# Later expert choices for the second tile, resident gate weights, and another order of jobs in the second mixer of a two-layer transformer kernel

## The diff under test

- VectorE makes the choice for head h of the second tile in step h + 1 instead of step h. Scores are kept in four buffers instead of two, and the waits count by the order of choices.
- GpSimd loads the row of the feed-forward gate behind the gathers of step 0, no longer ahead of the phase's first gather; VectorE waits for it in step 9 instead of at the start.
- Block 6 (gate columns) of the GLA input weights leaves the ring: it is loaded once into a place of its own. The ring holds blocks 1, 2, 3 for the projections in the second phase, then 0, 1, 4, 2, 5, 3.
- The jobs of the second mixer follow that order.

```diff
-    stream("gla_pre", gla_w_in[0], GLA_IN, (1, 2, 3, 6))
-    stream("gla_in", gla_w_in[0], GLA_IN, (0, 6, 1, 2, 3, 4, 5))
+    stream("gla_pre", gla_w_in[0], GLA_IN, (1, 2, 3))
+    stream("gla_in", gla_w_in[0], GLA_IN, (0, 1, 4, 2, 5, 3))
...
+        def scores_of(r):
+
+            r %= SCORE_BUFS
+            return head_scores[:, r, :] if r < 2 else route_at(0, 2, 2 * N_KEYS)[:, r - 2, :]
...
+        def chosen_late(f, i):
+
+            return [(f, 1, i - 1)] if 1 <= i <= PEER_HEADS else []
...
             def gla_pieces(name, n, t, j, ks):
...
-                w = wait_weights(pe, name, n)
+                if n == 6:
+                    w = low_w
+                    pe.wait_ge(low_w_in, 16)
+                else:
+                    w = wait_weights(pe, name, n)
...
                 job(1, 1, 1)
                 gate_products(0, (2, 3))
+                job(4, 0, 0)
+                gate_products(1, (0, 1))
+                job(4, 1, 1)
+                gate_products(1, (2, 3))
                 job(2, 1, 0)
-                gate_products(1, (0, 1))
+                decay_sums(0, 0)
+                job(5, 0, 1)
+                decay_sums(0, 1)
+                job(5, 1, 0)
+                decay_sums(0, 2)
                 job(3, 1, 1)
-                gate_products(1, (2, 3))
-                job(4, 0, 0)
-                decay_sums(0, 0)
-                job(4, 1, 1)
-                decay_sums(0, 1)
-                job(5, 0, 0)
-                decay_sums(0, 2)
-                job(5, 1, 1)
                 decay_sums(0, 3)
...
                 elif (name, b) == ("gla_pre", 3):
+                    query_read(1, PEER_HEADS - 1)
+                    sp.dma_start(low_w, gla_w_in[0].rearrange("(k p) n -> p k n", p=P)[:, :, 6 * WBLK:GLA_IN]
+                                 ).then_inc(low_w_in, 16)
...
-                if r >= 2:
+                if r >= SCORE_BUFS:
 
-                    act.wait_ge(idx_ready, r - 1)
-                act.activation(head_scores[:, r % 2, :], bank[b][:, 0:2 * P], ACT.Copy).then_inc(bank_drained[b], 1)
+                    act.wait_ge(idx_ready, chosen_no[route_by_no[r - SCORE_BUFS]] + 1)
+                act.activation(scores_of(r), bank[b][:, 0:2 * P], ACT.Copy).then_inc(bank_drained[b], 1)
...
-                    pool.wait_ge(idx_ready, route_no[step_of(g)] + 1)
+                    pool.wait_ge(idx_ready, chosen_no[step_of(g)] + 1)
+                    if not prev and i == 1:
+                        pool.wait_ge(residual_ready, (LAT_TILES, TILES + LAT_TILES)[PHASES[f][0]])
+                        gate(PHASES[f][0], 5, 1 if f == 0 else 0)
...
-                pool.wait_ge(residual_ready, LAT_TILES)
-                gate(0, 5, 1)
                 experts(0, False, False)
...
-                pool.wait_ge(residual_ready, TILES + LAT_TILES)
-                gate(1, 5, 0)
                 experts(2, False, True)
...
-                if not prev:
-                    dve.wait_ge(gate_loads, (16 * 3, 16 * 5)[layer])
...
-                    ahead = routed_in(f, i)[0]
+                    ahead = chosen_late(f, i)
...
                         if i == 9 and k == 0:
+                            if not prev:
+                                dve.wait_ge(gate_loads, (16 * 3, 16 * 5)[layer])
                             add_y(f, 0)
```

More of the change, by code:

```diff
@@ L65 @@
 RING = 8
+SCORE_BUFS = 4
 DIAGS = 8
@@ L263, in build @@
         ctx_v = slot_at(9216, LAT_TILES, VD)
+        low_w = slot_at(11264, KC, 2 * RANK)
         gate_low = at(9216, TILES, 2 * RANK)
@@ L305, in build @@
         late_rows = sem("late_rows")
+        low_w_in = sem("low_w_in")
         lat_out_in = sem("lat_out_in")
@@ L474, in build @@
                     route_no[one] = len(route_no)
+        def chosen_late(f, i):
+            return [(f, 1, i - 1)] if 1 <= i <= PEER_HEADS else []
+        chosen_no = {}
+        for f in range(len(PHASES)):
+            if f != 1:
+                chosen_no[f, 0, 0] = len(chosen_no)
+            for i in range(PHASE_STEPS):
+                for one in routed_before(f, i) + chosen_late(f, i):
+                    chosen_no[one] = len(chosen_no)
+        route_by_no = {r: one for one, r in route_no.items()}
         def step_of(g):
@@ L772, in gla_pieces @@
                     mm.then_inc(bank_filled[j], 1)
-                    weights_done[name, n] = turn[name, n, t]
+                    if n < 6:
+                        weights_done[name, n] = turn[name, n, t]
             def pre_work(x):
@@ L1315, in gla_project @@
                 gate_lns(0)
-                gla_copy("gla_in", 2, 1)
+                gla_copy("gla_in", 4, 0)
                 gate_exps(1, (0, 1))
-                gla_copy("gla_in", 3, 1)
+                gla_copy("gla_in", 4, 1)
                 gate_exps(1, (2, 3))
                 gate_lns(1)
-                gla_copy("gla_in", 4, 0)
+                gla_copy("gla_in", 2, 1)
                 decay_exps(0, 0)
-                gla_copy("gla_in", 4, 1)
+                gla_copy("gla_in", 5, 0)
                 decay_exps(0, 1)
-                gla_copy("gla_in", 5, 0)
+                gla_copy("gla_in", 5, 1)
                 decay_exps(0, 2)
-                gla_copy("gla_in", 5, 1)
+                gla_copy("gla_in", 3, 1)
                 decay_exps(0, 3)
@@ L1375, in copy_scores @@
                 b = wait_bank(act, ("scores", r))
-                if r >= 2:
-                    act.wait_ge(idx_ready, r - 1)
-                act.activation(head_scores[:, r % 2, :], bank[b][:, 0:2 * P], ACT.Copy).then_inc(bank_drained[b], 1)
+                if r >= SCORE_BUFS:
+                    act.wait_ge(idx_ready, chosen_no[route_by_no[r - SCORE_BUFS]] + 1)
+                act.activation(scores_of(r), bank[b][:, 0:2 * P], ACT.Copy).then_inc(bank_drained[b], 1)
             def gate(g):
-                act.wait_ge(best_ready, route_no[step_of(g)] + 1)
+                act.wait_ge(best_ready, chosen_no[step_of(g)] + 1)
                 act.activation(gate_num[:, g % 2, :], best[:, g % KEPT, :], ACT.Exp, bias=neg_best[:, g:g + 1],
@@ L1997, in route_half @@
                 largest(top[:, half, :], top_at_u[:, half, :],
-                        head_scores[:, r % 2, half * N_KEYS:(half + 1) * N_KEYS], rest_scores[:, half, :])
+                        scores_of(r)[:, half * N_KEYS:(half + 1) * N_KEYS], rest_scores[:, half, :])
             def route_sums():
```

## What the kernel has to compute

```python
def peer_ffn(h, w_query, sub_keys, u, v):            # 8 heads, top 16
    q = (t @ w_query).reshape(n_tok, PEER_HEADS, 2, PEER_HALF)
    s = jnp.einsum('thpd,hpnd->thpn', q, sub_keys)
    s_top, i_top = lax.top_k(s, PEER_TOPK)
    cand_s = s_top[:, :, 0, :, None] + s_top[:, :, 1, None, :]
    ...
    best_s, best_pos = lax.top_k(cand_s, PEER_TOPK)
    experts = jnp.take_along_axis(cand_i, best_pos, axis=-1)
    gates = jax.nn.softmax(best_s, axis=-1)
    act = jax.nn.gelu(jnp.einsum('td,thkd->thk', tb, jnp.take(u, eb, axis=0)), approximate=False)
    out = jnp.einsum('thk,thkd->td', gb * act, jnp.take(v, eb, axis=0))

def gla_project(h, w_in, gate_w, gate_b):
    q, k, v, r, g_f, g_b = jnp.split(h @ w_in, GLA_SPLITS, axis=-1)   # widths 512 512 1024 1024 16 16
    log_decay = log_sigmoid(g @ gate_w[i] + gate_b[i]) / GLA_GATE_NORM
    ...
```

## Where the time went without the edit

| | before |
|---|---|
| time, median of 3 runs | 2763.8 us (2760.35 to 2765.85) |
| the profiled execution: its own time, its span | 2762.68 us, 2760.9 us |
| busy: TensorE, VectorE, ScalarE, GpSimd | 71%, 61%, 22%, 60% |
| mean DMA rate over the span | 340 GB/s |
| DMA rate in full stretches (1400 to 1450 us) | 409 GB/s |
| VectorE idle before the first dot product of the first phase, at 348.99 us | 3.30 us |
| VectorE idle before the first dot product of the third phase, at 2043.01 us | 3.88 us |
| u gathers issued (L1525), v gathers (L1534) | 768, 768 |

### Its profile

One profiled execution on the slowest core, in us unless ns is written; L12 is line 12 of the kernel. 1 busy time (PEld: TensorE's weight loads), 2 busy tenths in 40 slices (PEclk: granted clock), 3 DMA queues, 4 the chain that ended last, 5 costly groups with the idle time before them and its releaser, 6 DMA issues.

```text
span 2760.9 us, 28796 instructions
## 1 busy us (share of the span) xinstructions
PE 1961.3 (71%) x9697; PEld 759.1 (27%) x9697; DVE 1685.7 (61%) x4065; ACT 611.2 (22%) x1607; POOL 1660.9 (60%) x1601
## 2 busy tenths in 40 slices
PE   3988867888767766767577776788856676656565
PEld 0443433433221212323122122135432231111110
DVE  1156489898744557987756444335469878554443
ACT  0123222323221222221222112231121212211211
POOL 2000067777777777777777777400047777777774
PEclk8998979888777878887789786798787886657767
DMA  9167489999999999999999999741159999999997
GB/s 347 47 228 283 149 320 391 382 401 401 399 382 407 410 409 406 387 404 405 408 409 408 406 408 407 303 168 46 61 201 363 398 384 375 385 380 409 409 409 304
DMA packets 284848, 938.69 MB, mean 340 GB/s; under 512 B 29280, under 2 KB 53872, under 8 KB 283808
## 3 DMA queue, kind: packets, MB, share of 16 engines
q0 software_dynamic: 225520, 819.01, 75.7%
q1 hardware_dynamic: 59184, 117.84, 11.7%
HBM read 935.60 MB, written 1.15 MB: 339 GB/s over the span
## 4 chain that ended last, share of the span: by engine, by line
PE 27%; POOL 26%; DMA 21%; issue 13%; DVE 12%; ACT 1%; DVEq 0%; SPq 0%; POOLq 0%; ACTq 0%
POOL work L1534 14%; POOL work L1525 12%; DMA work<-in_peer_v,work 10%; DMA work<-in_peer_u,work 8%; PE bank L964 8%; PE bank L769 4%; DVE work L2089 4%; PE bank L928 3%; PE bank L601 3%; PE bank L544 2%; DMA wring<-in_ada_w 1%; PE bank L881 1%; PE bank L637 1%; DVE att_stat L1742 1%; DVE bank L2060 1%
## 5 line engine op out<-in xcount | busy, mean ns | idle before, releaser
L964 PE MATMUL bank<-work,diag 64*64 64x512 f32 x6144 | 1010.3, 758 | 636.7 <-DMA work<-in_peer_v,work 370.3
L2089 DVE CUSTOM_DVE_ANT_0 work<-work 128x1024 f32<-128x1024 f32 x768 | 935.3, 1225 | 611.0 <-DMA work<-in_peer_u,work 605.0
L1534 POOL DMA_INDIRECT work<-in_peer_v,work x768 | 815.0, 1061 | 263.7 <-issue 189.7
L1525 POOL DMA_INDIRECT work<-in_peer_u,work x768 | 802.7, 1045 | 244.7 <-issue 232.7
L964 PEld LDWEIGHTS bank<-work,diag 64*64 64x64 f32 x6144 | 208.3, 156 | 1295.0 <-DMA work<-in_peer_v,work 804.7
L1397 ACT ACTIVATE diag<-cst,mod_rows 128x64 f32<-128x64 f32 x768 | 216.7, 338 | 396.4 <-DVE mod_rows L2048 219.4
L928 PE MATMUL bank<-wring,work 128*128 128x256 f32 x768 | 217.7, 446 | 4.8 <-ACT work L1143 4.3
L928 PEld LDWEIGHTS bank<-wring,work 128*128 128x128 f32 x768 | 170.6, 228 | 89.6 <-issue 61.3
L769 PE MATMUL bank<-wring,work 128*128 128x512 f32 (+1 forms) x352 | 164.1, 607 | 12.8 <-DMA wring<-in_gla_w_in 6.1
L1506 POOL DMA_DIRECT2D mod_dram<-work x12 | 6.8, 568 | 263.4 <-DVEq L1650 184.1
L769 PEld LDWEIGHTS bank<-wring,work 128*128 128x128 f32 x352 | 66.7, 213 | 122.2 <-issue 107.4
(11 more groups left out here) (225 smaller groups left out, 1899.5 us busy)
## 6 DMA issues: line engine op xcount, KB each, us to landing
wring<-in_ada_w SPq DMA_DIRECT2D x24, 2048.0 KB, 10.5
wring<-in_peer_wq SPq DMA_DIRECT2D x24, 1024.0 KB, 14.3
wring<-in_gla_w_in SPq DMA_DIRECT2D x9, 2048.0 KB, 13.4
work<-in_peer_u,work POOLq DMA_INDIRECT x768, 8.2
work<-in_peer_v,work POOLq DMA_INDIRECT x768
wring<-in_attn_w_out SPq DMA_DIRECT2D x4, 2048.0 KB, 15.1
wring<-in_attn_w_in SPq DMA_DIRECT2D x3, 2048.0 KB, 13.7
wring<-in_gla_w_out SPq DMA_DIRECT2D x2, 2048.0 KB, 7.8
```

What stands on the lines that cost most here:

```text
L964: mm = pe.matmul(bank[2 * s + r][c0:c0 + HALF, :], diag[rows, n % DIAGS, :], v_rows[rows, n % RING, half * WBLK:(half + 1) * WBLK], start= ...
L1525: pool.indirect_dma_start(u_rows[:, n % RING, :], None, expert_u, bass.IndirectOffsetOnAxis(idx[:, g % KEPT, k:k + 1], 0)).then_inc(u_in[n ...
L1534: pool.indirect_dma_start(v_rows[:, n % RING, :], None, expert_v, bass.IndirectOffsetOnAxis(idx[:, g % KEPT, k:k + 1], 0)).then_inc(v_in[n ...
L2089: dve.tensor_tensor_reduce(u_rows[:, m % RING, :], u_rows[:, m % RING, :], ffn_in[:, tiles[i // PEER_HEADS], :], 1.0, 0.0, ALU.mult, ALU.a ...
```

## Timing with the edit

Run time stayed within half a per cent, down by 0.4%.

| | before | after |
|---|---|---|
| median (lowest to highest), 20 runs each | 2765.0 us (2754.7 to 2774.9) | 2751.3 us (2742.4 to 2771.5) |
| ratio of after to before, 95% interval | | 0.996 (0.9945 to 0.9975), about -11 us |
| the profiled execution: its time, its span | 2762.68, 2760.9 us | 2770.38, 2768.6 us |
| the ratio when measured once more, other runs | | 0.9948 (0.9928 to 0.9968), about -14 us |

The account below looks back on a forecast made before the run. DMA engines, nearly full at 408 to 410 GB/s, bound the expert phases, except for holes at openings. Third phase -13, first -12, second mixer -8, earlier block +4: -29 us; some given back, so 2737 us, range 2725 to 2752.

Parts of the forecast that it names:

- the openings: Starts of first and third phase: gate load behind step 0 removes VectorE's idle 3.3 and 3.9 us; third-phase gathers start 7 us earlier.
- the second mixer: Narrow block out of the ring, loaded a phase earlier: about 9 us less, counted 8; second phase pays net 3 to 4.
- The late choices: Step 0, first and third phase: the second choice costs VectorE about 9 us, which leaves the step.
- The hole of 7 us in step 1 of the third phase: Third phase, step 1: transfers at 340 GB/s against 409, waiting for VectorE, a hole of about 7 us.
- The moved choice: The choice taken out of step 0 comes back in step 8, where the DMA engines set the pace.
- The rival: Dense steps behind the openings give the head start back, the earlier block lands fully on the saturated phase: about 2768 us.

## Looking back

### Why the prediction missed

The kernel became 11 to 14 us faster where 27 were forecast. The direction held, and so did the openings and the second mixer in the main. One term of the sum was mis-sized, the choices moved out of step 0, and it makes up nearly all of the miss: work was taken off VectorE, but the rows that VectorE needs next could not come sooner.

**The late choices: 18 us were counted, 3.6 to 7 came.** The forecast took the 9 us that a choice costs on VectorE (8.5 in the trace) as the time that step 0 would lose, in the first phase and in the third. With the late choices as the only change the kernel took 2761.1 us against 2766.3 (ratio 0.9987, -3.6 us, interval -7 to 0); taken out of the full change they cost 7.1 us (2761.0 against 2753.9). The cause is the next bound, which lay close by. In the third phase the transfers of step 0 were already as good as full before the change, 404 GB/s where full stretches have 409, and GpSimd issued each gather of it 0.30 us behind the last, without another wait. The step in the trace of before, from its first dot product to the next step's (stretch, its length, busy us of TensorE, weight loads, VectorE, ScalarE, GpSimd, clock, DMA share, GB/s):

```profile
2043.00:2080.30 37.30, 9.74 (x39) 7.15 (x37) 35.92 (x103) 5.26 (x10) 27.89 (x26) 0.66 1.03 404
```

After the change the step ran at 402 GB/s, VectorE waited 6.4 us in it for u rows (7.0 in the second profile) where it had waited for none inside the step, and it took 34.5 and 35.1 us instead of 37.3. The transfers were no faster than before, so the 2 to 3 us that it did lose came from the rows already gathered ahead of VectorE. That the gathers hold it there is shown by the kernel with its dot products over half of the columns: VectorE had another 8.5 us less to do in this step, waited 15.6 us for u rows, and the step took 35.3 us at 402 GB/s. In the first phase there was more room, 351 GB/s before the change, and step 0 fell from 46.0 to 39.7 and 43.0 us:

```profile
349.00:395.00 46.00, 25.38 (x90) 15.74 (x89) 43.91 (x132) 10.45 (x26) 30.27 (x27) 0.68 0.92 351
```

There a part of the freed time went to waits of VectorE for the attention work on TensorE, 3.1 us in one profile of after and 6.4 us in the other.

Step 0 of the two phases together became 8.3 us shorter with the late choices alone, and 7.1 and 11.0 us shorter by them in the full change. Of this 3.6 and 7.1 us reached the end of the kernel; no stage shows where the rest went.

**The hole of 7 us in step 1 of the third phase, which the forecast also named, was not there to be filled.** Transfers did run at 340 GB/s there, waiting for VectorE as the forecast said, but VectorE had 38.9 us of work in those 42. That work didn't change, and the step took 37.6 us instead of 38.1.

**The moved choice shows no cost in step 8.** The forecast said so. Across all profiles with full dot products steps 7 and 8 of the first phase scatter from 88.1 to 95.8 us, and not by whether they hold the choice.

**The openings: right, but for 2 us.** The idle time before the first dot product was forecast to go, 3.3 and 3.9 us, 7.2 in all. With the gate load moved and nothing else, the kernel took 2759.3 us against 2766.3 (ratio 0.9976, -6.6 us), and the openings are shorter by 3.3 and 3.9 us. That gathers start 10 us ahead of the first dot product gives no more than this: eight fill the ring, and the ninth waits for a buffer. In the first phase 2.1 of the 3.3 us came back in step 0 as waits of VectorE for the attention work on TensorE (48.1 us instead of 46.0), both with the gate load moved alone and in the full change without the late choices.

**The second mixer: right.** A win of 8 and a toll of 3 to 4 us in the second phase were forecast. The projections took 82.0 to 82.8 us instead of 90.1 to 91.5, and the second phase 666.2 to 667.0 instead of 662.1 to 662.9. The toll is one step, 4.8 us longer at the same 406 GB/s while the 2 MB weight block that is now loaded there comes in. This part alone measured -3 us, with an interval that includes zero; that it is a win rests on the stages.

The three parts measured alone add up to -3.6 - 6.6 - 3.0 = -13.2 us, close to the whole of 11 to 14. Each has an interval of some 4 us or more to either side, so whether one part is worth more beside another isn't shown.

**The rival** was that the dense steps behind the openings give the head start back, as the freed time of VectorE only moves the wait to the rings' buffers; the time would have been 2768 us. Its time was wrong and its mechanism half right. Behind step 0 nothing is given back: steps 1 to 6 of the first phase took 267.6 to 269.3 us in every profile with full dot products, with or without a head start. But in step 0 itself most of VectorE's freed time did turn into waiting, in the third phase 6.4 to 7.0 us for rows, and this is what the sum left out.

**What stays open.** One profiled execution of the kernel after spent 224.9 us in steps 10 to 14 of the third phase, seven other profiles (an execution of the same kernel among them) 204.6 to 206.6. That alone explains why this execution is 20 us slow. In it the v gathers (L1563; L1554 are the u gathers, L2117 the dot products) take longer to issue, 1.25 us on average in these steps instead of 1.01, and 80 of them make 19 us. Here GpSimd and VectorE of that execution, then of the kernel's other one:

```profile
2606.52 0.93 POOL L1554 DMA_INDIRECT work<-in_peer_u,work  x1 [0.30 <-issue]
2607.75 1.59 POOL L1563 DMA_INDIRECT work<-in_peer_v,work  x1 [0.30 <-PE bank L990]
...
2607.31 1.23 DVE L2117 CUSTOM_DVE_ANT_0 work<-work 128x1024 f32<-128x1024 f32 x1 [1.90 <-DMA work<-in_peer_u,work]
```

```profile
2619.61 0.93 POOL L1554 DMA_INDIRECT work<-in_peer_u,work  x1 [0.30 <-issue]
2620.85 1.01 POOL L1563 DMA_INDIRECT work<-in_peer_v,work  x1 [0.30 <-PE bank L990]
2622.17 0.94 POOL L1554 DMA_INDIRECT work<-in_peer_u,work  x1 [0.30 <-issue]
...
2619.82 1.23 DVE L2117 CUSTOM_DVE_ANT_0 work<-work 128x1024 f32<-128x1024 f32 x1 [1.32 <-DMA work<-in_peer_u,work]
```

In both a dot product is under way when the v gather's issue starts. In the first it has 0.79 us left and the issue takes 1.59 us, in the second it has 0.20 us left and the issue takes 1.01: the issue ends 0.8 us behind the dot product. Two issues then take 0.93 + 0.30 + 1.59 + 0.30 = 3.1 us, and the full rate wants two in 2.6. In the steady execution every v gather starts with about 0.2 us of a dot product left, in the slow one with 0.1 to 1.1. Why an execution settles into one rhythm or the other, and whether the change makes the slow one more frequent, wasn't tried. The times leave room for it: the 20 of after have ten below 2751 us and three above 2768.

### What to carry to other kernels

Work taken off an engine wins only up to the next bound in that same stretch, so read the stretch's transfer rate against the full rate (404 of 409 GB/s here) before counting the work as time, and cut the stretch at the step's own ends: a window that takes in the quieter time around the step shows a lower rate (393 from 2037 to 2083 us) and room that isn't there. Moving a load into a stretch where the transfers were full cost bytes over rate to within half a microsecond, and starting gathers earlier into a ring won only the idle time in front of the first dot product. Where single executions scatter by 1%, compare stage by stage over several profiles: the gains of 2 to 8 us were plain there, while one span pointed the wrong way.

### What the runs showed of the hardware

The issue of a gather on GpSimd (128 rows of 4 KB) takes 0.94 us and leaves 0.30 us to the next, so GpSimd alone can feed 524,288 bytes per 1.24 us, about 423 GB/s, barely above the 409 that the transfers reach, so stretched issues leave it little or no room.

How far an issue is stretched can be read from the trace of before. Of its 1536 issues 541 start while a dot product has more than 0.2 us left, and 530 of these last 0.81 us plus what is left of it, to within 0.03 us. An issue that a dot product joins only after its start is not stretched: the median of these is 0.94 us, the longest 1.15. Of the 225 issues over 1.2 us, 222 start under a dot product. The dot product isn't longer for it: 673 of the 768 start while an issue is running, and the longest of these takes 1.25 us where the usual one takes 1.22. With the products halved the mean issue fell from 1.05 to 0.98 us, the longest from 1.99 to 1.68, and the issues over 1.2 us from 225 to 95. The Trainium skill, "SBUF — State Buffer", section "Who interferes with whom", has a rule for this: a VectorE instruction with two inputs in SBUF contends with a GpSimd instruction that reads SBUF, and the ports that they share are an exclusive lock. The trace agrees on GpSimd's side, with the numbers above, and shows no wait on VectorE's; that the read port is what they meet on, no run here isolates.

In the slow stretch single 4 KB packets took long too: of about 3,600 in 40 us, some 100 took over 300 ns, up to 1.7 us, where the usual one takes 0.16; in the same stretch of the kernel before, of the late choices alone and of the halved products 2 to 5 did. The Trainium skill, "DMA: Bandwidth & Descriptors", section "SWDGE vs HWDGE vs iDMA", says that GpSimd writes the descriptors of its transfers into SBUF and that VectorE locks it out of there while it is in its 2-port performance mode. Whether a dot product runs in that mode, and whether the long packets cause the long issues or the other way round, no run here shows.
